# Norm vectors spread by products with ones, and D diagonals formed unit by unit, in an eight-core decoder layer

## The edit

The three norm vectors are loaded as single rows on partitions 0, 32 and 64. TensorE multiplies each by a row of ones (six f32 products of 512 columns into six PSUM banks, ahead of the first FFN's transposes); VectorE copies the first vector to SBUF, and ScalarE the other two, after the squares of the first four rows. The sync engine issues the identity and the three rows ahead of the input rows. The eight diagonals are no longer formed, stored and loaded: GpSimd forms the diagonal of every prompt unit in the mixer, between the copy of the second state (`stb(v, 2)`) and the copy of a convolution's tail (`cout(u, 2)`), into two buffers in turn. Lines that stay are marked by a blank.

```diff
     XMS = dscr("xms", [17, 128, 1024], BF16)
-    DGS = dscr("dgs", [8, 128, 512], BF16)
...
-    DGF, DCOL = F["YT"][:, 0:256], F["YT"][:, 256:272]
-    a = Arena(GUB - 8192, GUB)
-    DGX = a.get([128, 8, 512], BF16)
+    ht = F["HT"].rearrange("p a b -> p (a b)")
+    NVR, ONR = ht[:, 18 * 512:22 * 512].bitcast(F32), ht[:, 17 * 512:17 * 512 + 256].bitcast(F32)
...
     VV = a.get([128, 4, 32])
+    DG = [a.get([128, 2, 256], BF16)]; DGF = a.get([128, 256])
...
     SCD = a.get([128, 256])
-    DG = a.get([128, 2, 256], BF16)
+    DG.append(a.get([128, 2, 256], BF16))
...
     NWd = Progress(nc, "nw_full", table, 16)
+    NVd = Progress(nc, "norm_rows_full", table, 16)
...
     SCLd = Progress(nc, "carry_full", table, 16)
-    DCd = Progress(nc, "dcol_full", table, 16)
-    DGOd = Progress(nc, "diag_stored", table, 16)
-    DGd = Progress(nc, "diag_full", table, 16)
...
             if s == 0:
-                pe.wait_ge(*DGd.at(v))
+                pe.wait_ge(*PLd.at("diag", v))
+            dg = DG[v % 2]
...
             for j in range(2):
-                pe.matmul(p[:, j * 128:(j + 1) * 128], XSB[j][:, c], DG[:, 0, j * 128:(j + 1) * 128], start=False, stop=False, skip_group_check=True)
-                pe.matmul(p[:, j * 128:(j + 1) * 128], XSB[j][:, c], DG[:, 1, j * 128:(j + 1) * 128], start=False, stop=False, skip_group_check=True)
+                pe.matmul(p[:, j * 128:(j + 1) * 128], XSB[j][:, c], dg[:, 0, j * 128:(j + 1) * 128], start=False, stop=False, skip_group_check=True)
+                pe.matmul(p[:, j * 128:(j + 1) * 128], XSB[j][:, c], dg[:, 1, j * 128:(j + 1) * 128], start=False, stop=False, skip_group_check=True)
...
+        def norm_rows():
...
+            pe.wait_ge(*NVd.at("nv"))
+            for i in range(3):
+                for half in range(2):
+                    p = bank(2 * i + half, ((DVEd if i == 0 else ACTd), ("nw", i, half)))
+                    pe.matmul(p[:, :], ONR[32 * i:32 * i + 1, :], NVR[32 * i:32 * i + 1, half * 512:(half + 1) * 512], start=True, stop=True).then_inc(*PEd.up(("nwp", i, half)))
...
         pe.wait_ge(*DVEd.at("setup"))
+        norm_rows()
...
                     sqn(r)
+                for i in (1, 2):
+                    for half in range(2):
+                        a.wait_ge(*PEd.at("nwp", i, half))
+                        a.activation(out=F["NW"][i][:, half * 512:(half + 1) * 512], in_=BANK[2 * i + half][:, :], func=AF.Copy).then_inc(*ACTd.up(("nw", i, half)))
...
             if r.i == 0:
-                v.wait_ge(*NWd.at(ph))
                 if ph:
+                    v.wait_ge(*NWd.at(ph))
                     v.wait_ge(*SOd[1].at(15))
+                else:
+                    v.wait_ge(*DVEd.at("nw", 0, 1))
...
                 if not ph and r.i == 0:
-                    v.wait_ge(*PLd.at("diag", 7))
+                    v.wait_ge(*ACTd.at("nw", 2, 1))
...
         v.memset(SS[:], 0.0).then_inc(*DVEd.up())
+        v.memset(ONR, 1.0).then_inc(*DVEd.up())
...
         v.wait_ge(*DVEd.at("setup"))
+        for half in range(2):
+            v.wait_ge(*PEd.at("nwp", 0, half))
+            v.tensor_copy(F["NW"][0][:, half * 512:(half + 1) * 512], BANK[half][:, :]).then_inc(*DVEd.up(("nw", 0, half)))
...
                     rsn(r)
-                for j in range(4, 10):
+                for j in range(4, 11):
                     cast_ffn1(j, False)
-                g.wait_ge(*DCd.at("dcol"))
-                for gg in range(8):
-                    diag(gg)
-                g.wait_ge(*DGOd.at("diag"))
-                cast_ffn1(10, False)
...
-        def diag(gg):
...
-            if gg:
-                g.wait_ge(*PLd.now())
+        def diag(v):
...
+            gg, dg = v % 8, DG[v % 2]
+            if v == 0:
+                g.wait_ge(*CST2d.at("const2"))
+            else:
+                g.wait_ge(*PLd.at("diag", v - 1))
+            if v >= 2:
+                g.wait_ge(*PEd.at("y", v - 2, 3))
             for j in range(2):
-                c = 2 * gg + j
-                g.tensor_tensor(out=DGF[:, j * 128:(j + 1) * 128], in0=ID[:, :], in1=bc(DCOL[:, c:c + 1], [128, 128]), op=ALU.mult).then_inc(*PLd.up())
+                c = PF_D + 2 * gg + j
+                g.tensor_tensor(out=DGF[:, j * 128:(j + 1) * 128], in0=ID[:, :], in1=bc(PF[:, c:c + 1], [128, 128]), op=ALU.mult).then_inc(*PLd.up())
             g.wait_ge(*PLd.now())
-            g.tensor_copy(DGX[:, gg, 0:256], DGF).then_inc(*PLd.up())
+            g.tensor_copy(dg[:, 0, :], DGF).then_inc(*PLd.up())
             g.wait_ge(*PLd.now())
-            g.tensor_tensor(out=DGX[:, gg, 256:512], in0=DGF, in1=DGX[:, gg, 0:256], op=ALU.subtract).then_inc(*PLd.up(("diag", gg)))
+            g.tensor_tensor(out=dg[:, 1, :], in0=DGF, in1=dg[:, 0, :], op=ALU.subtract).then_inc(*PLd.up(("diag", v)))
...
                     stb(v, 2)
+                if up:
+                    diag(u)
...
-        def dg_load(v):
-            if v:
-                q.wait_ge(*PEd.at("y", v - 1, 3))
-            q.dma_start(out=DG.rearrange("p a b -> p (a b)"), in_=DGS[v % 8]).then_inc(*DGd.up((v,)))
...
                 t, gg = UNITS[u] if u is not None else (None, None)
-                if vp:
-                    dg_load(v)
...
+        q.dma_start(out=ID[:, :], in_=consts_d[:, C_ID:C_ID + 128]).then_inc(*CSTd.up(("const",)))
+        for i in range(3):
+            q.dma_start(out=NVR[32 * i:32 * i + 1, :], in_=nv[i:i + 1, :]).then_inc(*(NVd.up(("nv",)) if i == 2 else NVd.up()))
...
             nx_load(0, r)
-        q.dma_start(out=ID[:, :], in_=consts_d[:, C_ID:C_ID + 128]).then_inc(*CSTd.up(("const",)))
-        for i, row in enumerate((0, 1, 2)):
-            q.dma_start(out=F["NW"][i], in_=nv[row:row + 1, :].partition_broadcast(128).rearrange("p a b -> p (a b)")).then_inc(*(NWd.up((0,)) if i == 2 else NWd.up()))
...
         q.dma_start(out=W2[0:16, :], in_=srh).then_inc(*W0d.up(("rows0",)))
-        q.dma_start(out=DCOL, in_=pf_d[:, PF_D:PF_D + 16]).then_inc(*DCd.up(("dcol",)))
...
         q.dma_start(out=SCF, in_=SCB).then_inc(*SCFd.up(("scf",)))
-        q.wait_ge(*PLd.at("diag", 7))
-        q.dma_start(out=DGS.rearrange("g p c -> p g c"), in_=DGX).then_inc(*DGOd.up(("diag",)))
...

```

## What the kernel has to compute

```python
def rmsnorm(x, w):
    xf = x.astype(jnp.float32)
    y = xf * lax.rsqrt(jnp.mean(xf * xf, axis=-1, keepdims=True) + EPS)
    return (y * w.astype(jnp.float32)).astype(x.dtype)

def swiglu(x, wg, wu, wd):
    return (jax.nn.silu(x @ wg) * (x @ wu)) @ wd
...
    # mixer: RG-LRU branch, and the SSD branch
    y, ssd_h_new = ssd_scan(xh, dt, A, Bs.reshape(b, l, SSD_GROUPS, SSD_STATE),
                            Cs.reshape(b, l, SSD_GROUPS, SSD_STATE), ssd_h0)
    y = (y + p['ssd_d'][:, None] * xh).reshape(b, l, SSD_INNER) * jax.nn.silu(z.astype(f32))
...
def layer(x, pos, rg_h0, rg_buf, ssd_h0, ssd_buf, p):
    x = x + 0.5 * rmsnorm(swiglu(rmsnorm(x, p['n_ffn1_pre']), p['ffn1_wg'], p['ffn1_wu'], p['ffn1_wd']),
                          p['n_ffn1_post'])
    mix, new = mixer(rmsnorm(x, p['n_mix_pre']), pos, rg_h0, rg_buf, ssd_h0, ssd_buf, p)
    x = x + rmsnorm(mix, p['n_mix_post'])
    x = x + 0.5 * rmsnorm(swiglu(rmsnorm(x, p['n_ffn2_pre']), p['ffn2_wg'], p['ffn2_wu'], p['ffn2_wd']),
                          p['n_ffn2_post'])
```

## Baseline

| what | value |
|---|---|
| median of 3 runs | 2710.79 us |
| profiled execution | 2711.97 us |
| span of its slowest core | 2710.9 us |
| busy share: TensorE, VectorE, ScalarE, GpSimd | 84%, 52%, 47%, 31% |
| chain that ended last: PE, DVE, issue, DMA, ACT, POOL | 48%, 16%, 11%, 10%, 9%, 4% |
| root of the first row ready, VectorE's first product with the norm vector begins | 19.04 us, 22.67 us |
| norm vectors' transfers (`arena<-nv`, 3 of 512 KB) | 13.3 us from issue to landing |
| weight casting queue in 50 to 70 us, in 70 to 80 us | 123.2%, 78.6% of 16 engines' time |
| the mixer's three stretches 600 to 1000, to 1400, to 1900 us: GpSimd busy | 210.78, 189.69, 210.08 us |

### One profiled run, no edit

How to read it: one execution, slowest core, us unless ns; L and a number is a source line. 1 busy time by engine, 2 the same in 40 slices (tenths; PEclk the granted TensorE clock), 3 DMA queues, 4 the chain that set the end, 5 groups by cost and what they waited for, 6 DMA issues and landing times.

```text
span 2710.9 us, 49119 instructions; the slowest of 8 cores (2686.1 to 2710.9 us)
## 1 busy us (share of the span) xinstructions
PE 2271.2 (84%) x14522; PEld 1206.8 (45%) x14522; DVE 1417.8 (52%) x2255; ACT 1287.4 (47%) x2378; POOL 851.8 (31%) x1493
## 2 busy tenths in 40 slices
PE   5889895995777799988998789977757779999898
PEld 3334342442444455544554445543335544444444
DVE  1132313224887887777878878773446522322212
ACT  2132322123777777766777677765543322221211
POOL 5221212022755554543554344442222210010100
PEclk9999997997988899988999999988875589999999
DMA  9995654478997466555335353246449892121201
GB/s 181 171 142 83 109 71 82 63 135 125 158 137 152 98 136 134 123 137 174 98 120 156 119 168 106 88 148 220 187 165 272 267 308 102 55 78 32 90 1 55
DMA packets 278048, 355.61 MB, mean 131 GB/s; under 512 B 124678, under 2 KB 220942, under 8 KB 271212
## 3 DMA queue, kind: packets, MB, share of 16 engines
q1 hardware_dynamic: 121132, 287.90, 32.5%
q0 software_dynamic: 156656, 64.56, 23.1%
HBM read 365.66 MB, written 98.04 MB: 171 GB/s over the span
## 4 chain that ended last, share of the span: by engine, by line
PE 48%; DVE 16%; issue 11%; DMA 10%; ACT 9%; POOL 4%; SPq 1%; DVEq 1%; ACTq 0%; another core or an unknown queue 0%; POOLq 0%
PE bank L484 10%; PE bank L487 9%; PE bank L514 5%; PE bank L534 4%; DVE arena L1501 4%; PE bank L709 2%; DVE arena L1548 2%; PE bank L681 2%; DMA arena<-wd 2%; DMA arena<-mscr 2%; PE bank L691 2%; PE bank L699 1%; PE bank L550 1%; DMA arena<-xp 1%; ACT arena L1167 1%
## 5 line engine op out<-in xcount | busy, mean ns | idle before, releaser
L1501 DVE SCALAR_TENSOR_TENSOR arena<-arena 128x512 f32<-128x512 f32 (+1 forms) x600 | 451.1, 752 | 94.4 <-ACT arena L1067 26.5
L534 PE MATMUL bank<-arena 128*128 128x512 bf16 (+1 forms) x1920 | 413.1, 365 | 58.4 <-DMA arena<-dtw 19.0
L1472 DVE TENSOR_TENSOR arena<-arena,bank 128x512 bf16<-128x512 f32 x176 | 120.9, 687 | 521.1 <-PE bank L487 502.4
L484 PE MATMUL bank<-arena 128*128 128x512 bf16 x1408 | 343.6, 388 | 37.9 <-DVE arena L1440 9.4
L1005 ACT ACTIVATE arena<-bank 128x512 f32<-128x512 f32 x176 | 104.5, 596 | 488.7 <-PE bank L484 488.7
L487 PE MATMUL bank<-arena 128*128 128x512 bf16 x1408 | 335.1, 381 | 0.0
L514 PE MATMUL bank<-arena 128*128 128x512 bf16 (+1 forms) x1320 | 292.6, 381 | 0.6 <-DVE arena L1440 0.6
L534 PEld LDWEIGHTS bank<-arena 128*128 128x128 bf16 x1920 | 166.4, 103 | 240.0 <-issue 105.7
L484 PEld LDWEIGHTS bank<-arena 128*128 128x128 bf16 x1408 | 136.1, 99 | 201.4 <-issue 53.5
L487 PEld LDWEIGHTS bank<-arena 128*128 128x128 bf16 x1408 | 138.7, 99 | 169.6 <-issue 6.2
L1868 POOL TENSOR_SCALAR rs<-ss 128x1 f32<-128x1 f32 (+2 forms) x134 | 28.1, 209 | 570.4 <-ACT arena L938 391.1
(11 more groups left out here) (251 smaller groups left out, 4033.4 us busy)
## 6 DMA issues: line engine op xcount, KB each, us to landing
arena<-uscr SPq DMA_DIRECT2D x160, 512.0 KB, 6.5
arena<-mscr SPq DMA_DIRECT2D x40, 1280.0 KB, 8.9
arena<-x SPq DMA_DIRECT2D x46, 512.0 KB, 4.6
x<-arena SPq DMA_DIRECT2D x32, 512.0 KB, 5.8
arena<-sss SPq DMA_DIRECT2D x16, 1024.0 KB, 9.2
o_sss<-arena SPq DMA_DIRECT2D x16, 1024.0 KB, 6.2
arena<-xp SPq DMA_DIRECT2D x30, 512.0 KB, 5.0
uscr<-win POOLq DMA_DIRECT2D x48, 256.0 KB, 6.9
```

What stands on the lines that cost most here:

```text
L484: ins = pe.matmul(pg[:, :], F["WG"][j][:, k, o:o + 128], F["XNT"][:, k, :], start=k == 0, stop=k == 7)
L534: ins = pe.matmul(p[:, 0:t.T], slot[:, k * 256 + off:k * 256 + off + 128], X[:, k, 0:t.T], start=k == 0, stop=k == 7)
L1472: v.tensor_tensor(out=F["HT"][:, fc, :], in0=F["SG"][fc % 2], in1=BANK[2 * (fc % 2) + 1][:, :], op=ALU.mult).then_inc(*DVEd.up(("ht", ph, ...
L1501: v.scalar_tensor_tensor(out=xc[:, 0:T_], in0=wk[:, kk * sh:kk * sh + T_], scalar=PF[:, base + kk:base + kk + 1], in1=xc[:, 0:T_], op0=ALU ...
```

## Expected

First-FFN TensorE was taken as bound by weight arrival, the mixer by ScalarE's waits for GpSimd behind new work. 2710.8 - 11.5 + 5 gave about 2704 us, range 2692 to 2719 us.

## On the chip

Run time stayed within half a per cent, up by 0.33%.

The changed kernel is slower by a third of a per cent: 2718.93 us against 2709.39 us, each the median of 13 runs, ratio 1.0033 with a 95% interval of 1.0020 to 1.0046. Runs in which a die was disturbed count in these two medians and are left out of every ratio. In the profiled execution (2716.04 us) the slowest core is core 0 with a span of 2715.0 us. Lines of the profile are those of each execution's slowest core, unless a core is named; each kernel has one profiled execution.

A forecast was written before the change was run, and what follows sets the result against it.

The forecast's parts named there:

- The gain at the start: First FFN's first pass and head: earlier weight issues and norm vectors gain 6 + 4 + 1.5, about 11.5 us.
- the head: Kernel start, where VectorE waits for spread norm vectors before the first row: 1 to 2 us gained, 1.5 in the sum.
- the weights: First FFN: 30.6 us of issue delay removed; most of the 6.1 us stall and part of down weights' 9.7 us regained.
- The mixer's part: Mixer: GpSimd gets 73 us of diagonal work; a tenth or so comes through, less a little for loads: 5 us lost.
- the way to the other side: Mixer: half the diagonals' time reaches ScalarE and the chain, 36 us lost, about 2735 us; slower by over 0.2%: chance 0.18.
- The 32 diagonal loads: Mixer: loads leaving the sync queue take a little off the loss, within the 5 us counted; no separate size.

## Review

### Why the prediction was wrong

The prediction said 2704 us, 7 us faster; the kernel came out 9 us slower, ratio 1.0033 (1.0020 to 1.0046). The main cause: GpSimd's forming of a diagonal in each of 32 mixer units made the mixer 23.7 us longer, from 1290.5 to 1314.2 us in the median of the cores. With 30 of the 32 diagonals left out it took 1290.6 us again, and the kernel ran at 0.9934 (0.9905 to 0.9963) of the time before.

- **The gain at the start** was forecast at 11.5 us, from an earlier end of the weight issues and of the head. It was 12.1 us at the mixer's first unit. The sum held, its division did not, so that it held is partly luck. I gave the norm vectors 1.5 us; with them alone, and the diagonals as before, the first gate product came 4.5 us and the end of the first FFN 7.1 us earlier. I gave the weights 10 us, and they brought the other half, some 6 to 7 us; TensorE's waits for weights in the first 200 us fell from 16.4 to 10.2 us. What I missed at the head was that the identity, now issued first, was there at 3.1 instead of 15.0 us. In the median of the cores VectorE's first product with the norm vector began at 13.6 instead of 23.0 us; half of that reached the first gate product, as in the slowest core's trace ScalarE evicted the first turned row only after the fourth row's square and its own four copies of norm vectors (2.04 us).
- **The mixer's part is the step that failed.** I took a tenth or so of the 73 us of new GpSimd work to come through and counted 5 us. A third came through: 23.7 us of 78 us (in the mixer the cast took 0.67 and the subtraction 0.97 us in the mean, where they had taken 0.40 and 0.67 us at the start). The argument behind the tenth was GpSimd's 31% busy share and its 4% of the chain. Both are averages; what counted here is what stood behind the new work in the queue.
- **The larger mechanism was in the prediction, as the way to the other side:** the diagonals come just after GpSimd's wait for TensorE, when it is behind, and ahead of a product for which ScalarE already waited, 24.2 us in 22 waits from 680 to 1800 us. This is what happened: in the same stretch that wait went to 49.8 us. Four power operations of one element per partition, put in the diagonals' place, brought it to 50.6 us and kept six tenths (by the mixer's length, 1304.6 us) to eight tenths (by the timed ratio, 1.0015) of the loss; they held the queue somewhat longer than a diagonal, 3.05 against 2.64 us. The same diagonals formed a few operations earlier, ahead of the cast for which GpSimd waits for TensorE, gave back 11.7 us of the mixer by their order alone. I priced this way at 36 us, half of the work; it was a third, and I gave it too small a chance.
- **A second part I had not named**: the diagonals' reads and writes beside VectorE's. With the diagonals at the earlier place ScalarE's wait fell to 15.1 us, but the mixer still took 1302.5 us; with the tiny operations there it took 1289.8 us. VectorE's busy time in the mixer, median of the cores, was 987.9 us before and 995.4 us with the change; beside real diagonals it was 11.7 us more than beside tiny operations at the first place (995.4 against 983.7 us) and 9.7 us more at the earlier one (997.0 against 987.3 us). The Trainium skill, page "SBUF — State Buffer", section "SBUF: two separate sides", states that a VectorE operation with two SBUF inputs and a GpSimd operation that reads SBUF take a shared pair of ports in turn. The busy times of this case point the same way; that one blocks the other for a whole instruction, the runs do not show. In timed runs the two moved kernels stand at 0.9989 (0.9964 to 1.0014) and 0.9961 (0.9947 to 0.9976), so the size of this part, some 10 us, rests on the profiles, one execution of each kernel.
- **The 32 diagonal loads** that left the sync queue, for which I took something off, gave nothing that shows: without loads and without the work the mixer was as long as before, 1290.6 against 1290.5 us. A second kernel with the mixer of before took 1295.3 us, so an effect of less than some 5 us would not show.

### What to carry to other kernels

An engine that is a third busy is not free: before putting work into its queue, look which of its next results another engine already waits for, and place the work behind that result or ahead of the engine's own longest wait. Here an existing wait of 1.1 us a time (24.2 us in 22) had no slack, and 2.7 us of work in front of it doubled it. The cheapest probe for such a place is a kernel that leaves the work out, beside one that spends the same time there on one element per partition: together they divide the cost roughly into time and traffic before any ordering is tried. Read from the trace how long the small operations hold the queue (here 3.05 us where a diagonal held it 2.64 us), and compare the other engine's whole busy time over the same work, not one line of it: VectorE's convolution steps grew from 859 to 898 ns while one of its products fell from 711 to 614 ns.

### What the runs showed of the hardware

- The transfer of the identity (64 KB) took 11.95 us from issue when four input rows were issued ahead of it, and was there at 3.1 us when it was issued first at 1.06 us. So in these traces the place in the queue decided when this small transfer landed.
- Six f32 products of one row with 512 columns, which spread three vectors of 1024 over 128 partitions, took 3.80 us in all (the trace has two records to a product), against 13.3 us from issue to landing in the median of the three spreading transfers of 512 KB. The copies to SBUF come on top, two of 0.69 us on VectorE and four in 2.04 us on ScalarE:

```profile
4.01 3.80 PE L908 MATMUL bank<-arena 1*128 1x512 f32 x12 [4.01 <-DVE rs L1843]
```

- GpSimd's subtraction of 128x256 took 0.67 us alone at the start of the kernel before, 0.98 us in the median where the change puts it in the mixer, and 0.67 us with the diagonals moved ahead of the cast of the convolved x. The same instruction cost half as much again by where it stood. In turn the two products with the identity took 0.41 us each in the mean where the change puts them and 0.61 us when moved, so the whole diagonal became no cheaper. The subtraction with the change, and moved:

```profile
L2060 POOL TENSOR_TENSOR arena<-arena x32: 670/984/1022, 634.7 to 1783.1; 128x256 bf16<-128x256 f32 x32
```

```profile
L2060 POOL TENSOR_TENSOR arena<-arena x32: 667/670/1063, 632.7 to 1773.2; 128x256 bf16<-128x256 f32 x32
```
